# Split weights of the dense groups: each tile's columns side by side instead of alternating with the next tile's

### What does this kernel compute?

```python
def swiglu(h, wg, wu, wd):
    return (jax.nn.silu(h @ wg) * (h @ wu)) @ wd

# s5_mixer:          z = g @ w_glu + b_glu;  out = z[..., :D_MODEL] * sigmoid(z[..., D_MODEL:])
# shared_kv_rows:    kv = rmsnorm(h, norm_kv_g) @ kv_w
# nsa_mixer:         q = rope(hn @ w_q, pos);  ...;  o @ w_o
# trunk, per layer:  x = x + o
#                    x = x + swiglu(rmsnorm(x, norm_ffn_g[i]), ffn_w_gate[i], ffn_w_up[i], ffn_w_down[i])
#                    x = x + sigmoid(rmsnorm(x, norm_ple_g[i]) @ ple_w_gate[i]) * (p[i] @ ple_w_proj[i])
```

### What does the change do?

The helper that gives the view of a slot in `w_head` and `w_rest` no longer puts the pair index innermost. Both splits write through it and all matmuls of the dense groups read their weights through it, so a tile's 128 columns, which lay 8 bytes apart, now lie 4 bytes apart. The instructions, their count and their order stay.

```diff
     def pairs(t, u):
-        return t[:, u.slot, :].rearrange("p (q c e) -> p q e c", e=2, c=P)
+        return t[:, u.slot, :].rearrange("p (q e c) -> p q e c", e=2, c=P)
```

### What does the profiler show before the change?

How to read it: one execution, slowest core, us unless ns; L and a number is a source line. 1 busy time by engine, 2 the same in 40 slices (tenths; PEclk the granted TensorE clock), 3 DMA queues, 4 the chain that set the end, 5 groups by cost and what they waited for, 6 DMA issues and landing times.

```text
span 3225.4 us, 68754 instructions
## 1 busy us (share of the span) xinstructions
PE 3178.8 (99%) x27708; PEld 3040.6 (94%) x27708; DVE 1996.9 (62%) x2283; ACT 1553.3 (48%) x1929; POOL 519.6 (16%) x476
## 2 busy tenths in 40 slices
PE   7999999999999999999999999999999999999998
PEld 6999899999999999999999997866999999999998
DVE  7888888865655544555675546465655554455566
ACT  4555655644544444444554533354554444444454
POOL 5666666600000000000000006000000000000000
PEclk8999999999999999999999999999999999999999
DMA  6445555466566556565556559898556555666553
GB/s 183 146 149 161 170 160 157 139 182 187 176 189 178 185 184 192 176 187 184 180 182 183 183 183 313 284 354 263 184 181 184 175 189 182 183 176 189 183 179 130
DMA packets 384388, 608.39 MB, mean 189 GB/s; under 512 B 52537, under 2 KB 144986, under 8 KB 383882
## 3 DMA queue, kind: packets, MB, share of 16 engines
q1 hardware_dynamic: 351738, 539.06, 53.8%
q10 hardware_dynamic: 29392, 60.86, 5.6%
q0 software_dynamic: 3024, 5.22, 0.5%
HBM read 594.83 MB, written 26.94 MB: 193 GB/s over the span
## 4 chain that ended last, share of the span: by engine, by line
PE 94%; DVE 3%; DMA 1%; ACT 1%; issue 0%; POOL 0%; ACTq 0%; SPq 0%; DVEq 0%; POOLq 0%
PE psum L429 23%; PE psum L431 23%; PE psum L430 23%; PE psum L1081 4%; PE psum L1083 3%; PE psum L1082 3%; PE psum L1060 3%; PE psum L2436 2%; PE psum L2446 1%; PE psum L2484 1%; PE psum L1138 1%; PE psum L1164 1%; PE psum L2301 1%; PE psum L2327 1%; DMA taps_first<-in_cmp_k_w 1%; PE psum L2315 0%
## 5 line engine op out<-in xcount | busy, mean ns | idle before, releaser
L396 DVE TENSOR_TENSOR w_rest<-w_raw,w_head 128x1024 fp32r<-128x1024 f32 x776 | 973.1, 1265 | 944.4 <-ACT w_head L392 943.5
L392 ACT ACTIVATE w_head<-w_raw 128x1024 fp32r<-128x1024 f32 x776 | 909.8, 1183 | 944.6 <-PE psum L431 935.4
L429 PE MATMUL psum<-act_head,w_head 128*128 128x264 f32 x4224 | 1205.0, 285 | 1.6 <-DVE act_rest L2894 1.6
L431 PE MATMUL psum<-act_head,w_rest 128*128 128x264 f32 x4224 | 1200.6, 284 | 0.0
L430 PE MATMUL psum<-act_rest,w_head 128*128 128x264 f32 x4224 | 1199.7, 284 | 0.0
L429 PEld LDWEIGHTS psum<-act_head,w_head 128*128 128x128 f32 x4224 | 821.6, 195 | 2.4 <-issue 1.9
L430 PEld LDWEIGHTS psum<-act_rest,w_head 128*128 128x128 f32 x4224 | 822.2, 195 | 0.1
L431 PEld LDWEIGHTS psum<-act_head,w_rest 128*128 128x128 f32 x4224 | 821.6, 195 | 0.0
L429 PE MATMUL psum<-hid_head,w_head 128*128 128x264 f32 x1408 | 400.6, 284 | 0.0
L431 PE MATMUL psum<-hid_head,w_rest 128*128 128x264 f32 x1408 | 399.9, 284 | 0.0
L430 PE MATMUL psum<-hid_rest,w_head 128*128 128x264 f32 x1408 | 399.5, 284 | 0.0
(11 more groups left out here) (433 smaller groups left out, 4007.9 us busy)
## 6 DMA issues: line engine op xcount, KB each, us to landing
w_raw<-in_ffn_w_gate SPq DMA_DIRECT2D x176, 512.0 KB, 4.1
w_raw<-in_ffn_w_up SPq DMA_DIRECT2D x176, 512.0 KB, 4.5
w_raw<-in_ffn_w_down SPq DMA_DIRECT2D x176, 512.0 KB, 3.8
w_raw<-in_cache_cmp_k SPq DMA_DIRECT2D x256, 128.0 KB, 2.6
w_raw<-in_cache_cmp_v SPq DMA_DIRECT2D x256, 128.0 KB, 2.6
w_raw<-in_ssm_w_glu SPq DMA_DIRECT2D x64, 512.0 KB, 4.5
w_raw<-in_ple_w_gate SPq DMA_DIRECT2D x64, 512.0 KB, 4.2
w_raw<-in_kv_w SPq DMA_DIRECT2D x48, 512.0 KB, 3.8
```

The lines of the kernel that those rows point to most:

```text
L392: nc.scalar.activation(pairs(WH, u), tiles_of(RAW, u), ACT.Copy).then_inc(head_done, 1)
L396: nc.vector.tensor_tensor(pairs(WL, u), tiles_of(RAW, u), pairs(WH, u).bitcast(F32), ALU.subtract).then_inc(rest_done, 1)
L429: nc.tensor.matmul(o, wh, head, start=k == 0, stop=False)
L431: last = nc.tensor.matmul(o, wl, head, start=False, stop=k == UK * kunits - 1)
```

### How fast was the old version?

| | |
|---|---|
| time, median of 3 runs | 3228.39 us (3227.95 to 3229.16) |
| the profiled execution: span | 3225.4 us |
| TensorE matmuls busy | 3178.8 us (99%), 27708 instructions |
| TensorE weight loads busy | 3040.6 us (94%) |
| VectorE busy | 1996.9 us (62%) |
| ScalarE busy | 1553.3 us (48%) |
| GpSimd busy | 519.6 us (16%) |
| units split (L392, L396) | 776 |

### What did the forecast say?

The prediction took TensorE's instruction stream in the dense groups as the bound. Three quarters of a 37 us full difference, 28 us, added to the time before of about 3228 us, gave 3256 us, range 3224 to 3290 us.

### What happened to the run time?

Run time stayed within half a per cent, up by 0.36%.

| | before | with the change |
|---|---|---|
| time, median of 6 runs | 3228.26 us (3226.36 to 3229.16) | 3239.86 us (3238.09 to 3241.27) |
| ratio | | 1.0036, 95% interval 1.0026 to 1.0047 |
| span of the profiled execution | 3225.4 us | 3239.3 us |
| TensorE busy | 3178.8 us | 3190.5 us |
| mean interval of the dense matmuls | 120.18 ns | 120.84 ns |

The kernel became 11.6 us slower, as forecast in direction, but at less than half of the 28 us that the prediction worked out. The last row is the distance from one matmul's start to the next, averaged over the 18,554 such steps of the dense groups before the change (18,553 after); the 47 (48) steps over 140 ns, pauses in the stream, are left out, and their sum did not grow (10.96 and 10.91 us). The mean rose by 0.67 ns, and 18,554 x 0.67 ns = 12.4 us is about the whole loss.

What follows compares the result with a forecast made beforehand.

Steps and rivals of the forecast that it cites:

- the 28 us that the prediction worked out: Dense groups: three quarters of the 37 us full difference counted as the change's cost, 28 us or about 0.9%.
- TensorE's stream bounds the time: Dense groups: three matmul lines hold 69% of the chain; TensorE busy all 100 us, 835 matmuls, 119.8 ns each.
- The splits on ScalarE and VectorE, which write the weights, are off the path: Feed-forward stretch: VectorE works 46%, ScalarE 40%; what the splits gain or lose by another writing order cannot move the end.
- The gate projection's stream as the sample for side-by-side weights: Gate projection, neighbouring weights, activations read forward: 45 intervals at 121.8 ns, 2.0 ns more than the interleaved stream.
- the full difference: Dense groups: 2.0 ns more on each of 18,624 matmuls would cost 37 us.
- Part of it may belong to the direction of the activations, so I count three quarters: Dense groups: direction stays as it is, so three quarters of the 37 us count for the change, 28 us.
- That the kernel becomes slower: Whole kernel: slower by over 0.2% given 65%, within 0.2% 25%, faster by over 0.2% 10%.
- The way to a faster kernel, 4 ns off each weight load and so off each interval: Dense groups: loads at 191 against 195 ns; 4 ns off every interval saves 74 us, to 3154 us; faster given 10%.

### Why was the prediction right in direction and wrong in size?

**The main cause.** The change makes TensorE's stream of matmuls longer because weights that lie side by side make a matmul slower at some places where its activations begin, where alternating ones did not. (The activations lie in chunks of 264 numbers; a chunk "begins" at its lowest address, and the dense groups read it backward.) One chunk in four begins on a multiple of 256 bytes, and its matmuls start every 122.2 ns in place of 119.9; the others stay at 120.0 to 120.3 ns. The mean from start to start rose from 120.18 to 120.84 ns, and over 18,554 steps that is 12.4 us, against 11.6 us measured. With TensorE's reading alone changed and the writes left as they were, the kernel took 3239.5 us against 3239.9 us with the whole change. With side-by-side weights, moving all activations by 32 bytes moved the slow chunk to those that begin at 224 past a multiple of 256 and made them 124.7 ns (3247.4 us); letting every second chunk of the down projections begin on a multiple of 256 gave 3241.4 us, and letting none of them, 3237.4 us.

- **TensorE's stream bounds the time: right.** Its three dense lines hold 69% of the chain before and after, and TensorE is busy for the whole of a feed-forward window at the full granted clock.
- **The splits on ScalarE and VectorE, which write the weights, are off the path: right.** Each of ScalarE's 776 copies became 127 ns shorter (1183 to 1056 ns) and the time did not fall; ScalarE's idle time before them grew from 944.6 to 1045.3 us. VectorE's subtraction hardly changed (1265 and 1267 ns).
- **The gate projection's stream as the sample for side-by-side weights: near, and partly by luck.** The prediction took 121.8 ns from a small projection that reads its weights side by side but its activations forward, against 119.8 ns in the dense groups, and put the full difference of 2.0 ns at 37 us. The changed kernel with all its dense groups turned forward had 121.94 ns and 3259.3 us, 31 us over the kernel before. But the gate's own 45 intervals, unrounded, took 121.6 ns before and 121.2 ns in the trace of that forward kernel; from 121.2 ns the full difference would have been 26 us.
- **"Part of it may belong to the direction of the activations, so I count three quarters": this step failed.** It gave 1.5 of the 2.0 ns to the weights' order, which is the 28 us, and a quarter to the direction. The dense groups read backward, and there side-by-side weights cost 0.67 ns; turning the same kernel forward costs another 1.10 ns. So of these 1.77 ns together the change's part was a little over a third, and not three quarters. Nor does direction have a fixed price that could be taken off: forward costs 1.1 ns with side-by-side weights and 3.1 ns with alternating ones (3283.8 us). The gate's stream differed from the dense groups' in two things at once, and a share for each could not be read from it.
- **That the kernel becomes slower: right, and partly luck.** Going by the dense groups, the sample was longer mostly because it read forward. Against alternating weights that are also read forward, side-by-side weights are the faster order, by 24.5 us. What makes them slower backward, the start of one chunk in four, was not in the prediction.
- **The way to a faster kernel, 4 ns off each weight load and so off each interval: rightly doubted.** The load did become 7 ns shorter (195 to 188 ns), and the stream became longer all the same. The load overlaps the matmul before it, and here its own duration did not tell the interval.

In the kernel before, the four starts 0, 64, 128 and 192 all have 119.9 ns; that is what the alternating order buys, and it buys it only backward: forward, every chunk is above 122 ns. Four things stay open. Why the two layouts act on each other is not shown. The side-by-side weights always began 160 bytes past a multiple of 256; whether the slow start is set by the activations' address alone or by its distance from the weights' was not tried. Alternating weights were not run with chunks that begin between those four places. And the runs called forward read the activations and wrote the sums forward together, so which of the two costs the time is not shown.

The Trainium skill (TensorE: Matmul & The Clock Gate, "Step-by-step: what each phase is for") says that TensorE reads SBUF through two independent ports, one for the moving operand and one for the weights. The runs show that the two layouts do not act on the time independently: read backward, activations that begin on a multiple of 256 bytes take 119.9 ns per matmul with alternating weights and 122.2 ns with weights side by side.

### What carries over to other kernels?

Where TensorE is never idle, a layout is judged by the distance from matmul to matmul, split by tile and chunk: a mean of 0.6% hid one chunk in four at 2%. Weight order, reading direction and the start of each activation chunk are to be varied together, since the best choice of one turned around with another here (side by side lost 12 us backward and won 24 us forward). A sample stream taken from elsewhere in a kernel is a price only when it differs in nothing but the one thing that is changed.

### What did the runs show of the hardware that was not expected?

- Reading the activations and writing the sums backward is worth 55.6 us in this kernel with alternating weights (3283.8 against 3228.3 us) and 19.4 us with weights side by side, for the same count of instructions.
- With side-by-side weights and backward reading, a step of 32 bytes in the activations' start decides over 2 to 5 ns of an interval of 120 (weights beginning 160 past a multiple of 256): chunks that begin at 0 or 224 past a multiple of 256 have 122.2 to 122.7 and 124.7 ns, those that begin at 32, 64, 96, 128, 160 or 192 have 120.0 to 120.3 ns.
- A weight load with a step of 8 bytes takes 195 ns, one with neighbouring numbers 188 ns. The Trainium skill (SBUF — State Buffer, "Door 1: The DMA port swizzle") says that SBUF reads at full rate as long as a 16-byte line is hit at least twice, which a step of 8 bytes does; the trace agrees to within these 7 ns, and the faster load gave the slower stream.
